# Attention in a transformer block: evictions of transposed probabilities on ScalarE, the mix of differential heads one head earlier, and their scores in pairs

### Which function is being tuned?

```python
def mla_attention(q, k, v):              # 8 heads, 96-wide queries and keys, 64-wide values
    def one_block(args):                 # 128 queries at a time
        qb, blk = args
        sc = jnp.einsum('bhqd,bhkd->bhqk', qb, k).astype(jnp.float32) * scale
        sc = jnp.where(_chunk_causal_mask(blk, s), sc, -jnp.inf)
        p = jax.nn.softmax(sc, axis=-1).astype(v.dtype)
        return jnp.einsum('bhqk,bhkd->bhqd', p, v)
    ...

def diff_attention(q, k, v, lam):        # 4 heads, two maps of 64-wide queries and keys, 128-wide values
    def one_block(args):
        qb, blk = args
        sc = jnp.einsum('bhcqd,bhckd->bhcqk', qb, k).astype(jnp.float32) * scale
        sc = jnp.where(_chunk_causal_mask(blk, s), sc, -jnp.inf)
        p = jax.nn.softmax(sc, axis=-1)
        w = (p[:, :, 0] - lam * p[:, :, 1]).astype(v.dtype)
        return jnp.einsum('bhqk,bhkd->bhqd', w, v)
    ...
```

### What does the change do?

ScalarE evicts every group of transposed probabilities, from both banks, and VectorE none. The plan puts "W" of a differential head one unit earlier, behind "T" of the unit ahead of it and "PV" of the one before that, with both of its items scored by then. The two items of a differential head are always put together, and TensorE issues them at the second one: window by window of 512 columns, both halves of the 64-row operands one after the other, once the slots of both are free.

```diff
--- before.py
+++ after.py
@@ -98,19 +98,25 @@
         elif kind in ("oT", "xT"):
             group += 2
 
+    def score():
+        nonlocal scored
+        for _ in range(1 if scored % 16 < HM else 2):
+            put("S", scored // 16, scored)
+            scored += 1
+
     for n, (i, u) in enumerate(units):
         last = item(i, u) + (0 if u < HM else 1)
         while scored <= last:
-            put("S", scored // 16, scored)
-            scored += 1
-        if u >= HM:
-            put("W", i, u)
+            score()
         while scored < item(NT, 0) and scored <= last + (3 if scored // 16 < WIDE else 2):
-            put("S", scored // 16, scored)
-            scored += 1
+            score()
         put("T", i, u)
         if n:
             put("PV", *units[n - 1])
+        if n + 1 < len(units) and units[n + 1][1] >= HM:
+            while scored <= item(*units[n + 1]) + 1:
+                score()
+            put("W", *units[n + 1])
         if i and u in tail:
             put(tail[u], i - 1, 0)
     put("PV", *units[-1])
@@ -865,19 +871,25 @@
                         _, u = unit_of(n)
                         if n % 16 == 0:
                             pe.wait_ge(s_q[i % 2], 32 * (i // 2 + 1))
+                        if u >= HM and n == item(i, u):
+                            continue
                         if last_in_slots(n, 4) is not None:
                             pe.wait_ge(s_exp, last_in_slots(n, 4) + 1)
-                        for w in range(0, kb * P, 512):
-                            hi = min(w + 512, kb * P)
-                            if u < HM:
+                        if u < HM:
+                            for w in range(0, kb * P, 512):
+                                hi = min(w + 512, kb * P)
                                 m = pe.matmul(scores_of(n, w, hi), qTb[0:QK, i % 2, u, :], kT[0:QK, u, w:hi],
                                               start=True, stop=True)
-                            else:
-                                half = n - item(i, u)
-                                rows_ = slice(half * DH, half * DH + DH)
-                                m = pe.matmul(scores_of(n, w, hi), dqTb[rows_, i % 2, u - HM, :], dkT[rows_, u - HM, w:hi],
-                                              start=True, stop=True)
-                        m.then_inc(s_scores, 1)
+                            m.then_inc(s_scores, 1)
+                        else:
+                            for w in range(0, kb * P, 512):
+                                hi = min(w + 512, kb * P)
+                                for half in range(2):
+                                    rows_ = slice(half * DH, half * DH + DH)
+                                    m = pe.matmul(scores_of(n - 1 + half, w, hi), dqTb[rows_, i % 2, u - HM, :],
+                                                  dkT[rows_, u - HM, w:hi], start=True, stop=True)
+                                    if hi == kb * P:
+                                        m.then_inc(s_scores, 1)
                     elif kind == "T":
                         n = item(i, u)
                         if u < HM:
@@ -960,14 +972,12 @@
                     elif kind == "T":
                         U = (HM + HD) * i + u
                         for g in range(g0, g0 + i // 4 + 1):
-                            if g % 2 == 0:
-                                continue
                             k0, k1 = 4 * (g - g0), min(4 * (g - g0) + 4, i + 1)
                             act.wait_ge(s_T, g + 1)
                             if U >= 2:
                                 act.wait_ge(s_pv, U - 1)
                             act.activation(pT[:, U % 2, k0:k1, :].rearrange("p k n -> p (k n)"),
-                                           bank[5][:, 0:(k1 - k0) * P], ACT.Copy).then_inc(s_ev5, 1)
+                                           bank[PTB[g % 2]][:, 0:(k1 - k0) * P], ACT.Copy).then_inc((s_ev4, s_ev5)[g % 2], 1)
                     elif kind in ("oT", "xT"):
                         g = g0 if g0 % 2 else g0 + 1
                         half = g - g0
@@ -1038,15 +1048,6 @@
                         if u < HM:
                             v.wait_ge(s_exp, n + 1)
                             link(v.reciprocal(inv[:, U % 4:U % 4 + 1], total(n)))
-                        for g in range(g0, g0 + i // 4 + 1):
-                            if g % 2:
-                                continue
-                            k0, k1 = 4 * (g - g0), min(4 * (g - g0) + 4, kb)
-                            v.wait_ge(s_T, g + 1)
-                            if U >= 2:
-                                v.wait_ge(s_pv, U - 1)
-                            v.tensor_copy(pT[:, U % 2, k0:k1, :].rearrange("p k n -> p (k n)"),
-                                          bank[4][:, 0:(k1 - k0) * P]).then_inc(s_ev4, 1)
                     elif kind == "PV":
                         U = (HM + HD) * i + u
                         v.wait_ge(s_pv, U + 1)
```

### Where does the old version spend its time?

The page is one execution under the profiler, slowest core; times in us unless marked ns, Lnnn a source line. Parts: engine busy times, 40 slices in busy tenths (PEclk is TensorE's granted clock), DMA queues, the critical chain, the costliest instruction groups (busy, mean ns, idle before and its releaser), DMA issues. The chain is left out here.

```text
span 2604.1 us, 42480 instructions
## 1 busy us (share of the span) xinstructions
PE 2446.4 (94%) x16564; PEld 2125.5 (82%) x16564; DVE 966.6 (37%) x2837; ACT 495.6 (19%) x1267; POOL 225.1 (9%) x268
## 2 busy tenths in 40 slices
PE   5999998998999859999999999999999999999993
PEld 2555555556666549999999999999999999999993
DVE  2555555566666522222222222222222222222222
ACT  1121213233333211111111111111111111111112
POOL 0000000000000010001101010110100000000001
PEclk9999997789999879999999999999999999999997
DMA  9222223111100069777888888999999999999974
GB/s 342 78 69 83 68 83 114 42 62 35 35 31 8 22 220 322 240 238 242 257 251 256 272 270 272 274 282 282 283 303 289 298 297 296 298 287 301 296 213 146
DMA packets 471823, 524.59 MB, mean 201 GB/s; under 512 B 14110, under 2 KB 441716, under 8 KB 471644
## 3 DMA queue, kind: packets, MB, share of 16 engines
q1 hardware_dynamic: 458540, 484.47, 57.6%
q0 software_dynamic: 13104, 37.64, 6.4%
HBM read 482.89 MB, written 39.17 MB: 200 GB/s over the span
## 5 line engine op out<-in xcount | busy, mean ns | idle before, releaser
L1309 PE MATMUL scores<-arena 128*128 128x128 f32 (+11 forms) x8192 | 1033.4, 288 | 0.6 <-issue 0.6
L1309 PEld LDWEIGHTS scores<-arena 128*128 128x128 f32 x8192 | 1027.4, 196 | 0.9 <-issue 0.9
L1327 PE MATMUL bank<-arena 128*128 128x128 f32 (+11 forms) x4096 | 513.1, 284 | 0.0
L1327 PEld LDWEIGHTS bank<-arena 128*128 128x128 f32 x4096 | 503.0, 190 | 0.0
L1428 DVE TENSOR_SCALAR arena<-scores,arena 128x128 f32<-128x128 f32 (+11 forms) x256 | 93.4, 365 | 709.5 <-PE scores L1309 709.5
L1380 ACT ACTIVATE arena<-arena 128x128 f32<-128x128 f32 (+11 forms) x256 | 82.2, 321 | 1049.3 <-DVE arena L1428 1049.3
L1441 DVE TENSOR_SCALAR arena<-bank,arena 128x128 f32<-128x128 f32 (+11 forms) x256 | 108.6, 424 | 419.1 <-PE bank L1327 419.1
L511 PE MATMUL scores<-arena 128*128 128x512 f32 (+2 forms) x512 | 186.4, 525 | 3.1 <-ACT arena L578 3.1
L511 PEld LDWEIGHTS scores<-arena 128*128 128x128 f32 x512 | 97.7, 192 | 86.2 <-issue 57.8
L1235 POOL DMA_INDIRECT x_acc<-arena x49 | 77.0, 1572 | 731.8 <-issue 629.1
L958 ACT ACTIVATE arena<-scores,arena 128x128 f32<-128x128 f32 (+7 forms) x128 | 94.9, 741 | 235.3 <-DVE arena L1022 233.4
(11 more groups left out here) (244 smaller groups left out, 1822.7 us busy)
## 6 DMA issues: line engine op xcount, KB each, us to landing
arena<-in_w_gate_up_dram SPq DMA_DIRECT2D x256, 1024.0 KB, 6.8
arena<-in_w_down_dram SPq DMA_DIRECT2D x128, 1024.0 KB, 6.2
arena<-in_w_ada_dram SPq DMA_DIRECT2D x33, 512.0 KB, 3.9
arena<-in_x_dram SPq DMA_DIRECT2D x17, 512.0 KB, 4.3
arena<-in_w_ada_dram SPq DMA_DIRECT2D x4, 2048.0 KB, 16.2
arena<-in_w_in_dram SPq DMA_DIRECT2D x3, 2048.0 KB, 21.8
x_acc<-arena SPq DMA_DIRECT2D x10, 512.0 KB, 2.9
x_hat<-arena SPq DMA_DIRECT2D x10, 512.0 KB, 2.9
```

Of the source, the lines that this page charges most:

```text
L1309: m = pe.matmul(bank[j % 4][:, half * 256:half * 256 + n], w_slot[j // JP][:, k, lo:lo + 255:2], xT[:, k, 0:n], start=(k == 0), stop=(k == ...
L1327: m = pe.matmul(bank[4 + m_ % 2][:, 0:n], w_slot[NJ + m_ // MP][:, k, lo:lo + P], actT[:, k, 0:n], start=(k == 0), stop=(k == KD - 1))
```

### How fast was the old version?

| | |
|---|---|
| time before, median of 3 (lowest to highest) | 2599.29 us (2597.77 to 2602.17) |
| the profiled execution, its time and its span | 2605.79 us, 2604.1 us |
| PE busy over the span | 2446.4 us, 94% |
| DVE busy over the span | 966.6 us, 37% |
| ACT busy over the span | 495.6 us, 19% |
| first and last exponential of attention (ACT, L958) | start at 418.0 and 878.0 us |
| 750 to 800 us: PE, DVE, ACT busy | 47.44, 30.48, 16.55 us of 50 |
| 450 to 500, 500 to 550, 550 to 600 us: granted clock of PE | 0.77, 0.82, 0.93 |
| 600 us to 850 us: granted clock of PE | 0.97 to 1.00 |

### Did it help?

The kernel needs nearly the same time, 0.47% more.

The change made the kernel slower: 2614.08 us, median of 20 runs (2606.57 to 2622.9), against 2599.8 us for the kernel before in as many runs. The ratio is 1.0047, with a 95% interval of 1.0038 to 1.0057. The profiled execution of the changed kernel has a span of 2615.0 us, 10.9 us more than that of before.

A forecast was written before the change was run, and what follows sets the result against it. The prediction held the kernel bound by TensorE, VectorE close behind, where the change acts. It summed 11 us for the differential heads and 2 us for the drain to a 13 us gain: 2586 us, range 2572 to 2600.

The forecast's parts named there:

- The mix ahead of use: Attention, differential heads: the mix is ready before the transposes come up, so most of TensorE's 20.2 us wait goes.
- A gain of 2 to 3 us in the drain: End of attention: some 2 to 3 us of the drain goes; 2 us of it counted in the estimate.
- Both 64-row halves run together: Score pairs issued window by window: the two 64-row matmuls always overlap, about 2 us a pair, where before only at times.
- A floor on the period: Wide blocks, two score slots: period at least about 6.05 us against 6.81 us, a gain of 0.76 us a head.
- Heads of the other kind should gain nothing: Attention heads that are not differential: they run at TensorE's pace and should gain nothing.
- the sum: Whole kernel: 0.35 us average for 32 differential heads, 11 us, plus 2 us for the drain, 13 us gained.
- The granted clock of the early blocks I leave as it was: Early blocks of attention: TensorE's granted clock taken as unchanged, with no time added or removed.
- The way to the other side: ScalarE's 7.9 us waits triple, wide pairs wait a microsecond more, mix wait half removed: near 2611 us; slower, chance 0.10.

### Why was the prediction wrong?

**The main cause.** The changed kernel is slower because TensorE runs longer at its lower clock, not because its chain of work got longer. Over 19 and 20 runs, span times mean granted clock is 2511.9 us before and 2514.0 us after, 2 us apart, while span times (1 - clock) rose from 87.0 to 97.8 us, 10.8 us. In the profiles about 12 us of the 14.6 us that blocks 4 to 7 (the wide ones, with two score slots) gained are such loss, and three falls of the clock make up these 12 us. Each comes with the second of a couple of TensorE waits some 5 us apart at the step from head 7 to head 8, where the kernel before has no wait over 0.8 us: 1.5 to 2.1 us for the first differential pair, which must find both score slots free, and 1.8 to 1.9 us for a bank whose eviction stands in ScalarE's queue behind that pair's two exponentials. With useless matmuls put into these and one further wait of each of these blocks, all work of the change kept, the clock of blocks 4 to 6 was 1.00 again and the kernel took 2604.9 us instead of 2614.1, although span times clock rose by 7 us. With the evictions alone taken back it took 2602.7 us, with the pairs alone taken back 2604.5 us. The couple is not the only pattern, nor a sure one: in other profiles a fall of 10 us came behind a single wait of 1.4 us, and of two kernels with the same couple of 1.5 and 1.1 us in block 6 one had a fall and the other none.

The Trainium skill, "TensorE: Matmul & The Clock Gate", section "What's actually happening", says that the engine's clock passes through a gate that opens or halves it by how busy the engine has lately been. The trace agrees: 1.00 ahead of the two waits in block 6, 0.50 behind them, and 1.00 again after steady work. Section "A second HAM failure mode: psum-queue depth-cycling" of the same page tells of a bf16 kernel in which frequent short pauses between groups of matmuls made the clock swing. Here, in float32, a fall came with pauses of 1.47 and 1.89 us.

**The mix ahead of use removes most of 20.2 us of waiting (23.9 us with the end of attention).** Right in its mechanism: the wait for the mix, 23.9 us over all of attention, fell to 6.8 us. Worth little in the sum: with that step alone the kernel took 2598.0 us, a ratio of 0.9994 that can't be told from 1, as part of the wait moved on, in the first place to the scores of the latent heads, which waited 7.8 us for a slot where they had waited 1.8.

**A gain of 2 to 3 us in the drain at the end of attention.** Somewhat less: the last wait for the mix went from 3.69 to 2.13 us, so 1.6 us.

**Both 64-row halves run together.** Right: a pair of items in block 6 took 1.78 us at full clock in the changed kernel, and a single item 1.77 us in the kernel before. This paid for most of the added waits: in blocks 4 to 7 these grew by 14.7 us, while TensorE's busy time less its clock loss fell by some 11 us (265.0 less 5.1 before, 265.8 less 16.8 after); with the pairs alone it fell by 9 us (to 258.1 less 6.9). There was less to gain than the prediction thought, though. Of the three pairs it read in the last block, one had taken 2.00 us and one 2.84 us at full clock; the 3.47 us of the third were no missing overlap but half clock, as these stretches of the kernel before show (window, length, PE busy, instructions, granted clock, DMA):

```profile
865.00:867.50 2.50, 2.50 (x10) 0.63 0.00 0
867.50:870.00 2.50, 2.44 (x14) 0.68 0.00 0
```

**A floor on the period, because a pair waits for the whole pair before it.** The wait came, 14.1 us in 8 places. The step saw it as a cap on the gain, at the pace of one differential head after another: 6.05 us against a measured 6.81 us, 0.76 us a head. But the 6.81 us, from a pair at 865.30 us to the next at 872.11, held 1.7 us of clock loss by the two stretches above; without it they are about 5.1 us, under the floor, so that the pair of starts it was taken from had no gain to offer. In the last block of the changed kernel the same heads start 7.01 us apart (878.80 and 885.81 us), and the two before them 7.34 us (871.46 to 878.80) where they had been 7.00 us apart, all at full clock:

```profile
885.81 2.57 PE L889 MATMUL scores<-arena 64*128 64x512 f32 x8 [1.83 <-ACT arena L970]
```

The wait came elsewhere too: at the change from the other heads to the differential ones, where no wait had been over 0.8 us.

**Heads of the other kind should gain nothing.** No allowance was made for a loss: head 7, still one of those, got the second wait of the couple, and the scores of these heads waited 5.5 us for a slot where they had waited 1.8.

**The steps that failed.** Two did. The first is the sum: 11 us for the 32 differential heads and 2 for the drain, scaled from the pace of two pairs in the last block, which a fall of the clock had stretched by 1.7 us. At full clock the kernel gained nothing (2 us the other way), as the new waits took back what the mix and the pairs saved; that term was off by about 15 us, and alone it would have made the outcome "no change". The second turned it into a loss. "The granted clock of the early blocks I leave as it was" held in the profiles (34.1 and 32.5 us lost to it in blocks 0 to 3), but the clock of the later blocks was put at no change without a word, and there it cost some 12 us in the profiles. All terms were lengths at one fixed rate, and over all runs the clock was worth about 11 us.

**The way to the other side** had ScalarE's 7.9 us of waits triple, each of the 16 pairs in the wide blocks wait a further microsecond, and half of the mix wait stay, and ended near 2611 us. These terms as given add up to some 2621 us (15.8 and 16 more, 10 less). The waits for ScalarE's evictions did triple, from 9.2 to 28.3 us, and the time is near 2611, but that is luck in part: 5.6 us of the growth lie in blocks 0 to 3, where products with the values waited 13.5 us instead of 7.9, and come with the pairs (13.8 us with the evictions put back), and with evictions on ScalarE and the mix ahead, but without pairs, the kernel took only 2604.5 us. The clock, which made the loss, has no part in this way either.

**What stays open.** With the evictions alone moved, the kernel before took 2614.2 us, at the same mean clock as the changed one, but the one trace taken is of its fastest run (2604.4 us), so the place of its other falls is not known. With the pairs alone it took 2615.6 us, and by stretches of 2.5 us it lost more clock than before in blocks 0 to 3 (39.2 us against 34.1), for a reason that no run shows; in blocks 4 to 7 it grew by 5.7 us, of which only 1.8 us are clock. Why one wait is followed by a fall and the same wait elsewhere by none, the traces do not tell.

### What carries over to other kernels?

Where TensorE sets the pace, price a new wait twice: by its length, and by what it may do to the clock of the matmuls behind it; above all where two waits of a microsecond or two come a few microseconds apart, though here single waits of 1.4 to 2.1 us had falls behind them too. And look at the granted clock of the very stretch before taking a duration or a pace from it: a pair of 3.47 us in the trace of before was a pair of about 2 us at half clock. Multiply span by mean granted clock for both kernels before looking for the lost time in the chain of waits: if the products agree, the loss is clock. And an eviction moved to the engine that makes the exponentials also moves behind them in its queue, so the busy shares (ScalarE at 19 to 20%) don't tell what it costs.

### What was not expected of the hardware?

- Seven kernels with quite different waits have products of span and mean clock within 2510.0 to 2515.7 us; the eighth, with work added, has 2521.0. The spread between runs of one kernel is clock too: with the evictions alone moved the kernel took 2604.38 us at a mean clock of 0.966 and 2615.59 us at 0.962.
- Work that nobody needs, 20 matmuls of 0.75 us put into waits, made a kernel 9 us faster.
- Two score items on different halves of the array's rows, issued by turns, take the time of one: a pair took 1.78 us in block 6 of the changed kernel (8 records at 778.77 us), and a single item 1.77 us in block 6 of the kernel before, whose timeline has it as

```profile
772.47 1.77 PE L878 MATMUL scores<-arena 64*128 64x512 f32 x4
```
